# Opening of a hybrid decoder layer reordered: raw-input gates of two tiles, the third tile's squares summed by TensorE, the fourth tile's norm moved late in the first channel mixer

## What was changed

Tile 0 starts with `gw` steps of blocks 0 to 2; then tile 1 is squared and block 3 of tile 0 follows as `gw` instead of `gu`, and tile 1 gets four `gw` steps too. The scaled copies `xn` of tiles 0 and 1 come after all of these. Tile 2's norm takes the way of `xa`, `xo`, `xr`, without a raw copy. In the side list tile 3's norm moves behind constants, two position tables and the memory tokens; its squares are put one chunk at a time, with gaps. Memory tokens are fetched at the constants, and tile 3's first four chunks at the `mo` step. One more weight block is requested before the wait for tile 1. The planner gets assumed arrival times and another seed for the first 40 turns.

```diff
 def ffn1_steps(pace):
-    x1 = []
+    ns = PARTS[0][1]
     for c in range(8):
         pace.all([("xa", 0, c), ("xo", 0, c)])
-        x1 += [("xa", 1, c), ("xo", 1, c)]
-    pace.all([("xr", 0), ("gw", 0, 0), ("gw", 1, 0)] + [("xn", 0, c) for c in range(8)] + [("gw", 2, 0)])
-    pace.all(x1 + [("xr", 1), ("gw", 0, 1), ("gw", 1, 1)] + [("xn", 1, c) for c in range(8)] + [("gw", 2, 1)])
-    down = [x for t in JOINT[1] for x in down_steps(1, 0, t)]
-    pace.weave([[("gu", 1, 3, 0), ("gu", 1, 3, 1)] + [("gu", 1, j, 2) for j in range(4)]], [norm_steps("x", 2)], [down])
+    pace.all([("xr", 0)] + [("gw", j, 0) for j in range(3)])
+    for c in range(8):
+        pace.all([("xa", 1, c), ("xo", 1, c)])
+    pace.all([("xr", 1), ("gw", 3, 0)])
+    x2 = [[("xa", 2, c), ("xo", 2, c)] for c in range(8)]
+    n, d = [[("xn", t, c) for c in range(8)] for t in range(2)], [down_steps(1, 0, t) for t in range(2)]
+    for x in [[("gw", 0, 1), ("gw", 1, 1)], *x2[0:4], [("gw", 2, 1)], *x2[4:8], [("xr", 2), ("gw", 3, 1)], n[0][0:4],
+              [("nm", "x", 2, c) for c in range(8)], d[0][0:4], [("gu", 1, 0, 2)]]:
+        pace.all(x)
+    pace.weave([[("gu", 1, j, 2) for j in range(1, ns)]], [n[0][4:8] + d[0][4:8] + n[1] + d[1]])
+    pace.all(down_steps(1, 0, 2))
     joint(pace, 1, side_steps())
...
     x3 = norm_steps("x", 3)
     rope = [[[("rope", t)], [("rope1", t)], [("rope2", t)]] for t in range(NT)]
-    o = [[("const",)], [], x3[0:2], x3[2:4], [], [], x3[4:6], x3[6:8], x3[8:9], *rope[0], x3[9:11], x3[11:13], *rope[1], x3[13:15], x3[15:17]]
-    o += [[("mq", i)] for i in range(4)] + [[("mo",)], [], [("mn",)], []]
-    o += [[("mk", h)] for h in range(4)] + [[("mv", a, b)] for a in range(2) for b in range(2)]
-    return o + rope[2] + rope[3]
+    o = [[("const",)], [], *rope[0], *rope[1]]
+    o += [[("mq", i), ("mq", i + 1)] for i in (0, 2)] + [[("mo",)], [], [("mn",)], []]
+    o += [[("mk", h), ("mk", h + 1)] for h in (0, 2)] + [[("mv", a, b) for b in range(2)] for a in range(2)]
+    o += [x for c in range(8) for x in ([x3[c]], [])[:1 + c % 2]]
+    return o + [[x3[8]], x3[9:11], x3[11:13], x3[13:15], x3[15:17]] + rope[2] + rope[3]
...
+def root_step(w, t):
+
+    return ("xr", t) if (w, t) == ("x", 2) else ("on", w, t)
...
 def operations(step):
     k = step[0]
+    if k == "xa":
+        return "cS" if step[1] < 2 else "c"
...
     if k == "nm":
-        return [("on", *step[1:3])]
+        return [root_step(*step[1:3])]
...
+ARRIVAL = {("xa", 0): 8.0, ("gw", 0, 0): 13.0, ("xa", 1): 25.0, ("xa", 2): 40.0}
...
         t = self.choose(s)[0]
         for n in needs(s):
             t = max(t, self.ready.get(n, NEVER))
+        t = max(t, ARRIVAL.get(s[:3], 0.0))
         if s in DELAY:
...
-SEEDS = (725, 812, 0, 433, 157, 950, 727, 214, 0, 649, 881, 961, 568, 0,
+SEEDS = (0, 812, 0, 433, 157, 950, 727, 214, 0, 649, 881, 961, 568, 0,
...
+    pace.turn = 47
...
     if k == "xa":
-        return {"act": ("q",), "dve": ("x",)}
+        return {"act": ("q",), "dve": ("x",)} if step[1] < 2 else {"act": ("q",)}
...
                 for j in range(ns):
-                    pe.wait_ge(*after("a", ("gw" if f == 1 and t < 2 and base + j < 3 else "gu",
-                                            *(() if f == 1 and t < 2 and base + j < 3 else (f,)), base + j, t)))
+                    pe.wait_ge(*after("a", ("gw", j, t) if f == 1 and t < 2 and not part else ("gu", f, base + j, t)))
...
-                inverse_root(s, X[4 + s[1]][:], ps(("xo", s[1], 0), "n"))
+                inverse_root(s, X[(4, 5, 8)[s[1]]][:], ps(("xo", s[1], 0), "n"))
...
                 if (w, t) == ("x", 3):
+                    act.wait_ge(*after("n7", ("mn",)))
                     act.wait_ge(xs_in[c % 4], 16 * (1 + c // 4))
...
-                act.wait_ge(*after("o", ("nm", "x", 3, 7)))
+                act.wait_ge(*after("o", ("nm", "x", 2, 7)))
...
             if k == "xa":
                 t, c = s[1:]
+                if t == 2:
+                    continue
...
-                dve.wait_ge(*after("r", ("on", w, t)))
+                dve.wait_ge(*after("r", root_step(w, t)))
...
-                dve.wait_ge(*after("a", ("gw", 2, 1)))
+                dve.wait_ge(*after("a", ("gw", 3, 1)))
...
-            if s == ("gw", 2, 1):
-                sp.wait_ge(*after("a", s))
+            if s == ("xn", 1, 7):
+                sp.wait_ge(*after("n", ("xn", 0, 7)))
+                sp.wait_ge(*after("a", ("gw", 3, 1)))
                 e.dma_start(out=X[4][:, 0:256], in_=wa2_d).then_inc(wa2_in, 16)
+            if s == ("const",):
+                for i in range(4):
+                    e.dma_start(out=M[:, i, :], in_=mem_d[i]).then_inc(mem_in, 16)
+            if s == ("mo",):
                 for c in range(4):
                     x3_load(c)
-            if s == ("on", "x", 3):
-                for i in range(4):
-                    e.dma_start(out=M[:, i, :], in_=mem_d[i]).then_inc(mem_in, 16)
             if s[:3] == ("sq", "x", 3):
                 sp.wait_ge(*after("a", s))
                 x3_load(s[3] + 4)
...
         for n, block in enumerate(first):
-            if n == 3:
+            if n == 4:
                 pool.wait_ge(x_in[1][2], 16)
```

More of the change, by code:

```diff
@@ L261, in needs @@
         base, ns = (PARTS if k == "dn" else WIDE)[step[2]]
-        return [("gu" if k == "dn" else "gx", t, base + ns - 1, i)] + ({("dx", 1, 3): [("nm", "u", 1, 7)], ("dx", 2, 1): [("nm", "z", 0, 7), ("nm", "n", 1, 7)],
+        s0 = k == "dn" and t == 1 and step[2] == 0 and i < 2
+        return [("gw", 3, i) if s0 else ("gu" if k == "dn" else "gx", t, base + ns - 1, i)] + ({("dx", 1, 3): [("nm", "u", 1, 7)], ("dx", 2, 1): [("nm", "z", 0, 7), ("nm", "n", 1, 7)],
                                                                                                  ("dn", 2, 2): [("nm", "z", 1, 7)]}.get((k, t, i), []))
@@ L2105 @@
         NORM_BEFORE[_g] = max(_n, key=lambda x: AT_POSITION["nm", *x, 7])
-SQ_BEFORE = {("x", 3): ("x", 2)} | {("u", a): ("u", b) for a, b in zip(CLOSING[1:], CLOSING)}
+SQ_BEFORE = {("u", a): ("u", b) for a, b in zip(CLOSING[1:], CLOSING)}
 WIDE_OF = {j: base for base, ns in WIDE for j in range(base, base + ns)}
```

## What the kernel has to compute

```python
def _rmsnorm(x, g):
    x32 = x.astype(jnp.float32)
    y = x32 * lax.rsqrt(jnp.mean(x32 * x32, axis=-1, keepdims=True) + EPS)
    return (y * g.astype(jnp.float32)).astype(x.dtype)

def _swiglu(x, wg, wu, wd):
    return (jax.nn.silu(x @ wg) * (x @ wu)) @ wd
...
    h = x
    for l in range(DEPTH):
        h = h + 0.5 * _swiglu(_rmsnorm(h, ffn1_norm[l]), ffn1_wg[l], ffn1_wu[l], ffn1_wd[l])
        h = h + _mixer(...)   # latent attention, gated linear attention, cross-attention to mem
        h = h + 0.5 * _swiglu(_rmsnorm(h, ffn2_norm[l]), ffn2_wg[l], ffn2_wu[l], ffn2_wd[l])
    return _rmsnorm(h, final_norm)
```

## Where the time went without the edit

| | |
|---|---|
| time, median of 3 runs | 1744.09 us (1743.14 to 1745.88) |
| profiled execution, its own time | 1739.1 us |
| its span on the slowest core (core 6) | 1737.8 us |
| TensorE busy | 1624.0 us, 93% of the span |
| VectorE, ScalarE, GpSimd busy | 944.9, 723.7, 183.7 us |
| chain that ended last, by engine | TensorE 82%, DMA 6%, issue 4%, VectorE 4%, ScalarE 3% |
| chain, share of transfers of x into X | 4% of the span |

### Its profile

The page is one execution under the profiler, slowest core; times in us unless marked ns, Lnnn a source line. Parts: engine busy times, 40 slices in busy tenths (PEclk is TensorE's granted clock), DMA queues, the critical chain, the costliest instruction groups (busy, mean ns, idle before and its releaser), DMA issues.

```text
span 1737.8 us, 25678 instructions; the slowest of 8 cores (1723.8 to 1737.8 us)
## 1 busy us (share of the span) xinstructions
PE 1624.0 (93%) x7641; PEld 734.7 (42%) x7641; DVE 944.9 (54%) x1611; ACT 723.7 (42%) x1177; POOL 183.7 (11%) x337
## 2 busy tenths in 40 slices
PE   5893999999899999899999999999999989999996
PEld 2341445444344444344444444444444434444443
DVE  4742743666575545864546765444755544543336
ACT  3311212115545622668623547742478852201113
POOL 1010111101111111101001011001100000010000
PEclk9996999999999999999999999999999999999999
DMA  9297889985987889664359667446952355464432
GB/s 207 57 129 148 128 126 129 123 120 123 206 141 114 133 130 177 129 136 107 104 160 220 143 139 199 92 131 171 218 111 54 92 182 158 72 95 78 77 50 97
DMA packets 72933, 226.17 MB, mean 130 GB/s; under 512 B 8608, under 2 KB 12960, under 8 KB 72352
## 3 DMA queue, kind: packets, MB, share of 16 engines
q0 software_dynamic: 45024, 145.97, 50.8%
q1 hardware_dynamic: 27776, 78.56, 14.1%
HBM read 330.60 MB, written 35.39 MB: 211 GB/s over the span
## 4 chain that ended last, share of the span: by engine, by line
PE 82%; DMA 6%; issue 4%; DVE 4%; ACT 3%; DVEq 0%; POOL 0%; ACTq 0%; SPq 0%; POOLq 0%
PE ps_all L1072 30%; PE ps_all L1045 25%; PE ps_all L1083 10%; PE ps_all L1093 6%; DMA X<-x 4%; PE ps_all L1181 3%; PE ps_all L1168 3%; PE ps_all L1189 2%; DMA ring<-wm 1%; DVE X L1546 1%; DVE oa L1546 1%; DVE hS L1549 1%; ACT L1306 1%; DMA ring<-f1g 0%; ACT X L1306 0%
## 5 line engine op out<-in xcount | busy, mean ns | idle before, releaser
L1045 PE MATMUL ps_all<-nt,ring 128*128 128x512 bf16 x1344 | 319.2, 384 | 4.1 <-DMA ring<-wm 3.2
L1072 PE MATMUL ps_all<-nt,ring 128*128 128x512 bf16 x1408 | 311.2, 379 | 0.8 <-DVE oa L1546 0.5
L1072 PE MATMUL ps_all<-B,ring 128*128 128x512 bf16 x1312 | 293.1, 381 | 5.4 <-DVE B L1549 4.4
L1549 DVE SCALAR_TENSOR_TENSOR hS<-ps_all,hS 128x512 f32<-128x512 f32 (+1 forms) x312 | 204.1, 675 | 53.1 <-PE ps_all L1083 18.5
L1072 PEld LDWEIGHTS ps_all<-nt,ring 128*128 128x128 bf16 x1408 | 137.2, 98 | 166.1 <-issue 2.8
L1339 ACT ACTIVATE F<-ps_all 128x512 f32<-128x512 f32 x104 | 61.8, 594 | 337.1 <-PE ps_all L1072 328.1
L1045 PEld LDWEIGHTS ps_all<-nt,ring 128*128 128x128 bf16 x1344 | 132.3, 99 | 163.3 <-issue 11.9
L1083 PE MATMUL ps_all<-oa,ring 128*128 128x512 bf16 x848 | 191.8, 386 | 5.8 <-DVE oa L1546 5.8
L1072 PEld LDWEIGHTS ps_all<-B,ring 128*128 128x128 bf16 x1312 | 128.2, 98 | 162.0 <-issue 12.8
L1546 DVE TENSOR_TENSOR oa<-F,ps_all 128x512 bf16<-128x512 f32 x104 | 71.3, 686 | 205.0 <-PE ps_all L1072 185.1
L1448 ACT ACTIVATE P<-ps_all 128x512 bf16<-128x512 f32 (+1 forms) x288 | 148.4, 578 | 48.8 <-PE ps_all L1168 47.7
(11 more groups left out here) (211 smaller groups left out, 1598.0 us busy)
## 6 DMA issues: line engine op xcount, KB each, us to landing
ring<-wb SPq DMA_DIRECT2D x84, 512.0 KB, 4.5
ring<-f2g POOLq DMA_DIRECT2D x66, 512.0 KB, 6.2
ring<-f1g POOLq DMA_DIRECT2D x44, 512.0 KB, 9.2
wb<-wm POOLq DMA_DIRECT2D x28, 512.0 KB, 19.3
ring<-wm POOLq DMA_DIRECT2D x28, 512.0 KB, 7.8
ring<-f2d POOLq DMA_DIRECT2D x28, 384.0 KB, 5.5
ring<-wb SPq DMA_DIRECT2D x36, 256.0 KB, 3.1
outT<-hS SPq DMA_DIRECT2D x16, 512.0 KB, 3.1
```

The source lines that it names most:

```text
L1045: i = e.matmul(out, lhsT=w[:, k, col:col + 128], rhs=source(k), start=k == 0, stop=k == nk - 1)
L1072: i = e.matmul(ps(s, name), lhsT=w[:, o + c, :], rhs=source, start=c == 0, stop=c == 7)
L1549: return e.scalar_tensor_tensor(out=out, in0=in0, scalar=scalar, in1=in1, op0=op0, op1=op1)
```

## On the chip

The edit saved 0.82% of the run time.

The changed kernel takes 1729.82 us (median of four runs) against 1743.62 us of the kernel before on the same chip: ratio 0.9918, 95% interval 0.9899 to 0.9938. So it is faster, by about 14 us and not by the 34 forecast, and outside the range of 1697 to 1726 us.

A forecast was written before the change was run, and what follows sets the result against it. TensorE, busy 93% of the span, was taken to bound the kernel, so opening losses show up at the end. 8 + 30 - 4 = 34 us less gave 1710 us, range 1697 to 1726.

The forecast's parts named there:

- the opening: First 84 us: TensorE, idle 5.4 and 4.6 us at low clock, gets gate products of raw input meanwhile; 8 us net won.
- the charge for new waits: Position tables directly on the constants, little slack for the fourth tile's second reading: VectorE and ScalarE wait at times; 4 us charged.
- The hole: Between 130 and 170 us TensorE idles 27.9 us at the matmul summing the fourth tile's squares; 30 us counted as removed.
- The forecast way to slower: Twelve late pieces through loaded queues need 120 us against about 90; with late memory and position data, about 1750 us; slower 0.04.

## Afterwards

### Why the prediction was wrong

The main cause of the measured outcome: the kernel before lost 27.9 us on TensorE between 130 and 170 us, because the fourth tile's pieces of x came through DMA engines that were filled with bf16 copies of the mixer's weights. The change moved the step that suffered, but not the traffic, so only part of the gain stayed. With the copies cut from 42 blocks to 3 (the later tiles then read those three in place of all), the kernel before takes 1708.46 us and the changed one 1707.98 us: no hole in the one, no gain from the other.

The step of the prediction that failed is that it carried the gains to the end undiminished, with nothing in its sum for transfers that take a lead back: of the 19.7 us won by the end of the second of the first channel mixer's six parts 6.3 were taken back by the attention's first values, which the copies explain, and 9.0 were gone at the end of the span. Two terms were mis-sized besides: the opening, 1.1 us for 8, and the charge for new waits, 8.3 us for 4. The hole itself came out near its forecast, 26.9 us for 30.

**The hole is removed: right, and nearly the size forecast.** The prediction counted 30 us for the sum of the fourth tile's squares, which stood in TensorE's order before its input was there. In the changed kernel no wait of it is left. The first channel mixer runs in six parts of three or four hidden blocks each. Counted from the end of the first part to the end of the second, as the mean of the eight cores, the stretch fell from 75.6 us (176.4 - 100.8) to 57.0 (156.7 - 99.7); with the position tables moved out of the way as well it fell to 48.7 (148.3 - 99.6). So the removal itself is worth 26.9 us.

**The charge for new waits: the right place, half the size.** The prediction named the position tables, which now follow directly on the constants, and charged 4 us, as it took TensorE to be able to run about four gate steps (of 16 matmuls) ahead of VectorE and ScalarE, which run in order. VectorE waited 10.1 us for the positions, then had the table to compute between the gate products, and TensorE waited 3.6 and 2.9 us on it and ran at a clock of 0.83 in the two windows of 10 us where it did. Moving the tables behind the memory tokens' norm shortened this stretch by 8.3 us. That run took 0.9888 of the time before, against 0.9918 for the change alone. The order alone did not make these waits: with the tables left in place and the copies cut, the positions land in 3.5 us instead of 10.2, VectorE waits 2.8 us for them, TensorE 1.9 us on it, and the stretch takes 49.2 us. The prediction named late position data only in its way to slower, not in this term.

**The opening: wrong by nearly the whole term.** The prediction took 8 us net of 10 us idle and 4 us of low clock. Measured, the first part ends 1.1 us earlier (99.7 against 100.8), and the kernel with only the fourth tile's part of the change, and the old opening, took 0.9911 of the time before against 0.9918 for both. Only part of the idle time went, and the low clock stayed. On one core the waits went from 10.9 to 6.5 us, and seven more matmuls took 1.5 us of that back (at 0.216 us each). The 2.9 us that TensorE still waits for VectorE's normalised copies came where VectorE was busy for 10.69 of 12 us, at a clock of 0.76 in that window, and the next 32 matmuls took 11.30 us instead of the 6.9 that they need at 0.216 us. In the kernel before the 63 matmuls behind its wait for such copies took 17.88 us instead of 13.6: the same loss of some 4 us. The prediction had seen VectorE busy for 9.79 and 7.84 of 12 us in the old idle stretches and still counted most of them, and of the clock, as won.

**The missing term: the lead is given back.** The prediction said that what TensorE loses in the opening shows up at the end, and so added up the gains and carried the sum to the end. But of the 19.7 us won by the end of the second part, 13.4 were left at the attention's first values and 10.7 at the end of the span. In the kernel before, the hole was also the time in which the transfers caught up: from 160 to 300 us the DMA engines were busy for 87%, and for 62% in the first 40 us of it, right behind the hole. In the changed kernel they are busy for all of it (a share of 1.01 in the profile), the blocks of down weights (f1d) take 24.8 us to land instead of 15.5, and TensorE waits 5.4 us on them in the mean of the eight cores, where it did not wait on them at all before. Without the copies the share is 45%, those waits are gone, and the way from the second part's end to the attention's first values takes 256.7 us instead of 266.4. It took 260.1 us in the kernel before, and with the position tables moved, which made the lead 8.4 us larger, it grew to 269.4 us: the more was won early, the more was taken back.

The sum as measured, over the eight cores: 1.1 + 26.9 - 8.3 - 6.3 - 2.7 = 10.7 us, where 8 + 30 - 4 = 34 was forecast. (The last two are the lead lost between the second part and the attention's first values, and from there to the end; 13.8 us is the difference of the medians of the slowest core. No run shows where the 2.7 us went: that last way took 1298.5 us in the changed kernel, 1296.4 with the tables moved and 1295.8 in the kernel before.)

**The forecast way to slower** was that the late pieces of x, at some 10 us each, would not arrive in time through the loaded queues. They did take 18.7 us each in the median, but the order gave them that time, and TensorE never waited on their sum. The way to slower also named late position data, and that did cost time, as said above. The traffic struck elsewhere, at the weight blocks.

The Trainium skill, on the page "DMA: Bandwidth & Descriptors", section "Queues, rings and completion order", says that each DMA engine goes round between the queues that have work for it, a packet at a time. What the runs show agrees as far as they go: pieces of x come through SyncE's queue and the copies through GpSimd's, and yet a piece took 19.9 us beside the copies and 5.3 us without them. How the engines switch, no run here shows.

What stays open, besides the 2.7 us: the copies could delay the weight blocks by taking the engines' time or by standing ahead of them in the same queue of GpSimd; no run tells these apart. The waits for the mixer's own first blocks (5.7 and 2.6 us without the copies, 6.0 and 3.9 with them) have another cause, which was not looked for.

### What to carry to other kernels

When a wait on a transfer is found on the critical path, ask first what else those DMA engines carry just then and whether any of it is needed soon; moving the step that waits hides the symptom, and the traffic strikes the next step. Before a removed wait is counted in full, look at the DMA share of the stretch behind it: at 0.87, with a hole in which the transfers caught up, the lead is not free. An idle stretch of one engine in which another is busy for most of the time, here 9.79 and 7.84 of 12 us, is not to be counted as won before it is clear that this other engine gets less to do.

### What the runs showed of the hardware

The busy share of the DMA engines says little of the GB/s that stand beside it: 1.01 stands beside 142 GB/s from 160 to 300 us in the changed kernel, with the copies, and 1.00 beside 253 GB/s at 24 to 36 us, when pieces of x are fetched. Part of this is how the profile counts. Cutting 39 copies took 17.44 MB from its count of bytes moved (226.17 to 208.73 MB), but 34.86 MB from what was read of the chip's main memory (330.60 to 295.74 MB) and 17.43 MB from what was written (35.39 to 17.96 MB): a copy that is converted from f32 to bf16 is counted by its bf16 bytes alone.

The cut took the share from 1.01 to 0.45 and the GB/s from 142 to 85 in the stretch from 160 to 300 us, and the landing of an f1d block of 512 KB from 24.8 to 5.6 us. Copies that are 8% of the bytes counted in the whole kernel, but some 40% in that stretch, made most of that block's time to landing.
